# Two condition units ahead of the last opening weights, half of an output projection plain, one condition unit moved behind the branch weights

### What does this kernel compute?

```python
cs = jax.nn.silu(c)
mod = (cs @ w_cond[l] + b_cond[l]).reshape(b, N_COND, d)
sh1, sc1, g1, sh2, sc2, g2, sh3, sc3, g3 = [mod[:, i, None, :] for i in range(N_COND)]
h = x * (1.0 + sc1) + sh1
x = layer_norm(ALPHA * x + FFN_RES * g1 * swiglu(h, ffn1_w1[l], ffn1_w3[l], ffn1_w2[l]), ...)
h = x * (1.0 + sc2) + sh2
mix = hybrid_mixer(h, positions, w_in[l], ..., w_out[l])
x = layer_norm(ALPHA * x + g2 * mix, ln2_g[l], ln2_b[l])
h = x * (1.0 + sc3) + sh3
x = layer_norm(ALPHA * x + FFN_RES * g3 * swiglu(h, ffn2_w1[l], ffn2_w3[l], ffn2_w2[l]), ...)

# the end of hybrid_mixer
merged = (jax.nn.sigmoid(merge_a) * (attn @ w_branch_attn)
          + jax.nn.sigmoid(merge_c) * (conv @ w_branch_conv))
return merged @ w_out
```

### What does the change do?

The order of the stream in the opening becomes: condition units 6 and 7, then weights 6 and 7 (before: 6, two weights, 7). `FIRST_TILES` follows it: all tiles of the first chunk come before the late tiles of the second, and these go weight by weight. The last two of the four units of the output projection become plain: the second half of the merged tokens is copied to an f32 tile by ScalarE and not split, and TensorE multiplies it with `raw`. One condition unit that followed the first unit of `mc1` follows the last branch weight, `c1`.

```diff
-PLAIN |= set(TAIL)
+PLAIN |= set(TAIL) | set(MIX["out"][2:])
...
-         ("cond", 6), ("weight", 6), ("weight", 7), ("cond", 7)]
+         ("cond", 6), ("cond", 7), ("weight", 6), ("weight", 7)]
...
-                    ("ma0", 1), ("ma1", 0), ("mc0", 0), ("mc1", 0), ("q", 1)):
+                    ("ma0", 1), ("ma1", 0), ("mc0", 0), ("c1", 0), ("q", 1)):
...
-               + [(k, 0, part) for k in range(4, 7) for part in range(2)]
-               + [(k, 1, part) for part in range(2) for k in range(4, 7)]
-               + [(7, j, part) for j in range(2) for part in range(2)],
+               + [(k, 0, part) for k in range(4, 6) for part in range(2)] + [(k, 0, part) for k in range(6, 8) for part in range(2)] + [(k, 1, part) for part in range(2) for k in range(4, 8)],
...
-        mg_a, _ = place("mg_a", [P, KD, P], F32R, gc_at)
-        mg_b, _ = place("mg_b", [P, KD, P], F32R, gch_at)
+        mg_a, o = place("mg_a", [P, KD // 2, P], F32R, gc_at)
+        mg_b, o = place("mg_b", [P, KD // 2, P], F32R, o)
+        merged_t, o = place("merged_t", [P, KD // 2, P], F32, o)
...
                 pe.wait_ge(mg_ready, kh + 1)
-                pe.wait_ge(lo_done, SPLIT_NO[w] + 1)
+                if kh == 0:
+                    pe.wait_ge(lo_done, SPLIT_NO[w] + 1)
+                else:
+                    pe.wait_ge(raw_in[slot], 16 * (s // RAW_SLOTS + 1))
...
+                        cols = slice(kk * NB + c0 % NB, kk * NB + c0 % NB + c1 - c0)
+                        if kh == 0:
+                            mm = products(ps[:, bank, 0:c1 - c0], mg_a[:, kk, :], mg_b[:, kk, :],
+                                          *split_parts(w, cols), kk == 0, False)
+                        else:
+                            mm = pe.matmul(ps[:, bank, 0:c1 - c0], merged_t[:, kk, :],
+                                           raw[:, slot, cols], start=False, stop=(kk == 3))
...
-            read_merged(1, 6)
+            act.wait_ge(mg_ready, 1)
+            read_merged(merged_t, 1, 6, mg_ready)
...
             merge(1, "a1", 2, "c1", 3)
             lows(MIX["out"][1] + 1)
-            split_merged(1, 6)
             norm_coefs(1, 64)
```

More of the change, by code:

```diff
@@ L132 @@
 N_START = 4 * TOGETHER[0]
-START = [("cond", 0), ("cond", 1), ("weight", 0), ("weight", 1), ("cond", 2), ("cond", 3),
-         ("weight", 2), ("weight", 3), ("cond", 4), ("cond", 5), ("weight", 4), ("weight", 5),
-         ("cond", 6), ("weight", 6), ("weight", 7), ("cond", 7)]
+START = [("cond", 0), ("cond", 1), ("weight", 0), ("weight", 1), ("cond", 2), ("cond", 3), ("weight", 2), ("weight", 3), ("cond", 4), ("cond", 5), ("weight", 4), ("weight", 5), ("cond", 6), ("cond", 7), ("weight", 6), ("weight", 7)]
 def stream_order():
@@ L319, in encoder_block @@
         sig_c, _ = place("sig_c", [P, D], F32, t2_at)
-        mg_a, _ = place("mg_a", [P, KD, P], F32R, gc_at)
-        mg_b, _ = place("mg_b", [P, KD, P], F32R, gch_at)
+        mg_a, o = place("mg_a", [P, KD // 2, P], F32R, gc_at)
+        mg_b, o = place("mg_b", [P, KD // 2, P], F32R, o)
+        merged_t, o = place("merged_t", [P, KD // 2, P], F32, o)
+        assert o <= late
         mg, _ = place("mg", [P, D], F32, late)
@@ L799, in out_unit @@
                 w = MIX["out"][i]
+                s = PLACE[("weight", w)]
+                slot = s % RAW_SLOTS
                 pe.wait_ge(mg_ready, kh + 1)
-                pe.wait_ge(lo_done, SPLIT_NO[w] + 1)
+                if kh == 0:
+                    pe.wait_ge(lo_done, SPLIT_NO[w] + 1)
+                else:
+                    pe.wait_ge(raw_in[slot], 16 * (s // RAW_SLOTS + 1))
                 for c0, c1, bank in Y_PARTS[1][:1] if n == 0 else Y_PARTS[1][1:]:
                     for kk in range(4):
[L804 to L807, removed]
+                        cols = slice(kk * NB + c0 % NB, kk * NB + c0 % NB + c1 - c0)
[5 more added lines that the diff above has]
+                                           raw[:, slot, cols], start=False, stop=(kk == 3))
                     if i == 3 and c1 < D:
@@ L1085, in _, with read_merged @@
             read_gate_row(1)
-            def read_merged(n, bank):
+            def read_merged(dst, n, bank, done):
                 act.wait_ge(mg_turned, n + 1)
-                copy(mg_a[:, 4 * n:4 * n + 4, :], ps[:, bank, :].rearrange("p (i t) -> p i t", i=4))\
-                    .then_inc(mg_hi, 1)
+                copy(dst[:, :, :], ps[:, bank, :].rearrange("p (i t) -> p i t", i=4)).then_inc(done, 1)
             highs(MIX["a1"][-1] + 1 + AHEAD)
-            read_merged(0, 0)
+            read_merged(mg_a, 0, 0, mg_hi)
             highs(MIX["out"][0] + 1 + AHEAD)
-            read_merged(1, 6)
+            act.wait_ge(mg_ready, 1)
+            read_merged(merged_t, 1, 6, mg_ready)
             highs(MIX["out"][-1] + 1 + AHEAD)
@@ L1520, in merge @@
                 dve.tensor_tensor(mg[:, cols], mg[:, cols], mg_t[:, :], ALU.add).then_inc(mg_done, 1)
[L1522 to L1526, removed]
             lows(MIX["c1"][-1] + 1)
@@ L1530, in _ @@
             lows(MIX["out"][0] + 1)
-            split_merged(0, 0)
+            dve.wait_ge(mg_hi, 1)
+            dve.tensor_tensor(mg_b[:, :, :], ps[:, 0, :].rearrange("p (i t) -> p i t", i=4),
+                              mg_a[:, :, :].bitcast(F32), ALU.subtract).then_inc(mg_ready, 1)
             merge(1, "a1", 2, "c1", 3)
             lows(MIX["out"][1] + 1)
-            split_merged(1, 6)
             norm_coefs(1, 64)
```

### What did one profiled run look like?

One profiled execution on the slowest core, in us unless ns is written; L12 is line 12 of the kernel. 1 busy time (PEld: TensorE's weight loads), 2 busy tenths in 40 slices (PEclk: granted clock), 3 DMA queues, 4 the chain that ended last, 5 costly groups with the idle time before them and its releaser, 6 DMA issues.

```text
span 428.3 us, 4643 instructions; the slowest of 8 cores (419.5 to 428.3 us)
## 1 busy us (share of the span) xinstructions
PE 387.1 (90%) x1784; PEld 297.1 (69%) x1784; DVE 347.1 (81%) x444; ACT 222.5 (52%) x246; POOL 1.4 (0%) x6
## 2 busy tenths in 40 slices
PE   6869699999999999979989999759889999989992
PEld 4647478768888888958458754448755788868982
DVE  4487777799888888884889789677868889898876
ACT  3634447754435446542564156377428768567620
POOL 0000000000000000000000000000000000000000
PEclk9989789999999999998999999898999999999998
DMA  7999997999999999997999999999998999999971
GB/s 182 326 330 339 334 337 236 306 331 334 340 335 340 341 341 331 340 343 251 301 330 333 337 341 340 340 340 329 318 344 288 285 335 346 347 340 343 352 254 49
DMA packets 20728, 134.94 MB, mean 315 GB/s; under 512 B 2337, under 2 KB 4001, under 8 KB 4706
## 3 DMA queue, kind: packets, MB, share of 16 engines
q1 hardware_dynamic: 20562, 134.65, 94.4%
q10 hardware_dynamic: 144, 0.00, 0.0%
HBM read 134.12 MB, written 0.52 MB: 314 GB/s over the span
## 4 chain that ended last, share of the span: by engine, by line
PE 59%; DVE 19%; DMA 14%; ACT 5%; issue 2%; SPq 0%; DVEq 0%; ACTq 0%
PE ps L447 14%; PE ps L448 13%; PE ps L449 13%; DMA raw<-stream 12%; DVE w_lo L1151 8%; PE ps L454 5%; PE ps L453 5%; DVE raw L1137 5%; DMA xm<-x_main 2%; ACT w_hi L845 2%; PE ps L466 2%; PE ps L575 2%; PE ps L556 1%; PE ps L519 1%; ACT hi_start L845 1%
## 5 line engine op out<-in xcount | busy, mean ns | idle before, releaser
L1151 DVE TENSOR_TENSOR w_lo<-raw,w_hi 128x2048 fp32r<-128x2048 f32 x73 | 165.5, 2287 | 29.8 <-ACT w_hi L845 29.7
L845 ACT ACTIVATE w_hi<-raw 128x2048 fp32r<-128x2048 f32 x73 | 137.6, 1914 | 59.9 <-DMA raw<-stream 58.7
L1137 DVE SCALAR_TENSOR_TENSOR raw<-raw,silu_c 128x1024 f32<-128x1024 f32 x72 | 84.8, 1216 | 6.0 <-DMA raw<-stream 6.0
L447 PE MATMUL ps<-w_hi,h_a 128*128 128x512 f32 (+1 forms) x200 | 77.3, 386 | 12.5 <-DVE w_lo L1151 11.4
L449 PE MATMUL ps<-w_lo,h_a 128*128 128x512 f32 (+1 forms) x216 | 81.4, 377 | 0.0
L448 PE MATMUL ps<-w_hi,h_b 128*128 128x512 f32 (+1 forms) x200 | 74.8, 374 | 0.0
L447 PEld LDWEIGHTS ps<-w_hi,h_a 128*128 128x128 f32 x200 | 38.1, 190 | 24.2 <-issue 10.1
L449 PEld LDWEIGHTS ps<-w_lo,h_a 128*128 128x128 f32 x216 | 41.8, 194 | 7.6
L454 PE MATMUL ps<-w_lo,h_a 128*128 128x512 f32 (+1 forms) x120 | 45.0, 375 | 0.0
L466 PE MATMUL ps<-raw,h_full 128*128 128x512 f32 x96 | 42.5, 595 | 0.9 <-ACT h_full L954 0.9
L448 PEld LDWEIGHTS ps<-w_hi,h_b 128*128 128x128 f32 x200 | 38.4, 192 | 5.9 <-issue 0.2
(11 more groups left out here) (210 smaller groups left out, 429.2 us busy)
## 6 DMA issues: line engine op xcount, KB each, us to landing
raw<-stream SPq DMA_DIRECT2D x125, 1024.0 KB, 15.5
raw<-stream SPq DMA_DIRECT2D x6, 256.0 KB, 13.2
xm<-x_main SPq DMA_DIRECT2D x1, 512.0 KB, 10.5
raw<-stream SPq DMA_DIRECT2D x1, 512.0 KB, 14.6
out<-xm SPq DMA_DIRECT2D x2, 256.0 KB, 2.1
pre<-x_halo SPq DMA_DIRECT2D x1, 256.0 KB, 11.7
tab<-table SPq DMA_DIRECT2D x1, 151.5 KB, 2.6
pos_i<-pos ACTq DMA_DIRECT2D x1, 1.0 KB, 2.2
```

The source lines that it names most:

```text
L447: pe.matmul(dst, a, hi, start=first, stop=False)
L845: act.activation(hi_tile(SPLIT[split]), raw[:, s % RAW_SLOTS, :], ACT.Copy)\
L1137: dve.scalar_tensor_tensor(out=row, in0=row, scalar=1.0, in1=silu_c[:, :], op0=ALU.mult, op1=ALU.mult, accum_out=mod[:, v, k:k + 1]).then_ ...
L1151: dve.tensor_tensor(w_lo[:, slot, :], raw[:, slot, :], hi_tile(w).bitcast(F32), ALU.subtract)\
```

### How fast was the old version?

| | before |
|---|---|
| time, median of 3 runs | 430.02 us (428.28 to 431.37) |
| profiled execution | 430.04 us |
| its span on the slowest core | 428.3 us (all cores: 419.5 to 428.3) |
| TensorE busy | 387.1 us (90%) |
| VectorE busy | 347.1 us (81%) |
| ScalarE busy | 222.5 us (52%) |
| moved by DMA | 134.94 MB, mean 315 GB/s |
| chain that ended last | TensorE 59%, VectorE 19%, DMA 14%, ScalarE 5% |

### What did the forecast say?

The stream of weights and condition units was taken to bound the kernel almost everywhere, at 330 to 346 GB/s. From 430.0 us, 3.0 us (opening) and 1.5 us (mixer) were subtracted, giving 425.5 us, range 422.5 to 428.5.

### What happened to the run time?

New time over old: 0.993, so faster.

| | before | after |
|---|---|---|
| time, median of 22 runs each | 431.0 us | 427.3 us |
| ratio after / before, undisturbed executions | | 0.993 (95% interval 0.9911 to 0.9948) |
| span of the profiled execution, slowest core | 428.3 us | 424.3 us |
| spans of all cores | 419.5 to 428.3 us | 419.7 to 424.3 us |
| mean span of the eight cores | 423.4 us | 422.2 us |

In part of the executions, in all 26 of the opening's part alone, some pairs of cores run at a granted clock of 0.81 from the start of the second feed-forward network on and end some 11 us later, so ratios are taken over the others, and the experiments also compare the spans of undisturbed cores, those that kept their clock. The change makes the kernel 0.7% faster, some 3.0 us, where the medians of all runs differ by 3.7 us.

What follows compares the result with a forecast made beforehand.

Steps and rivals of the forecast that it cites:

- the sum: Whole kernel: opening's 3.0 us and mixer's 1.5 us, both taken in full from 430.0 us, giving 425.5 us.
- The opening's term: At 187 to 192 us, TensorE's wait for the first feed-forward network's last weight shortens: 2.5 to 3.5 us gained.
- The mixer's term: Mixer: moved condition unit keeps about 1 us; with the plain output units, second norm about 1.5 us forward.
- The forecast's way to a slower kernel: Moved unit and plain products hold second norm 3 us longer, opening's lead spent in full ring: about 433 us; slower 0.04.
- the forecast's 2.2 us: Mixer's output projection: TensorE's wait for a low part, 2.2 us, goes when units become plain.

### Why was the prediction right, and what it mis-sized?

The time was forecast at 425.5 us with 422.5 to 428.5 us, from 430.0 us; measured were medians of 427.3 us against 431.0 us, and 0.7% or 3.0 us less over the executions in which every core kept its clock. Direction, place and range were right, and the sum of 4.5 us was too large by half.

**The main cause.** The larger part of the gain, some two thirds by estimate, comes from the order of the opening, and the rest from the mixer. Before, weights 4 to 7 of the opening could only be closed once the last condition unit had been multiplied, at 62.4 us, behind two low parts, so their slots came free late and close together and the stream ran dry: 224 to 313 GB/s on the eight cores from 60 to 72 us, 271 GB/s in the mean. With both condition units in front, the last is multiplied at 55.5 us and the stream runs at 326 to 335 GB/s. With this reorder alone the stream keeps 332 to 346 GB/s on all cores; with the rest of the change alone it falls to 233 to 317 GB/s as before. TensorE does not feel the stop when it happens. It feels it at 187 to 192 us, where it waited for the last weight of the first feed-forward network (busy 2.4 of 5 us, after the change 4.6). With the reorder alone that wait is 0.4 us on all eight cores; with the rest of the change alone it is 0.4 to 2.1 us.

**The opening's term held on the slowest core, in part by luck.** It had been forecast at 2.5 to 3.5 us, as a shorter wait of TensorE. The chain of the slowest core enters the mixer 3.4 us earlier, 201.45 against 204.81 us. Of this the wait gave 2.2 us (2.6 to 0.4 us); another 1.7 us came from TensorE's clock, which before fell to its lower level behind that wait and after did not, and for which the forecast had no term. The latest core's first norm comes 2.2 us earlier (200.9 against 203.1 us), the eight cores' in the mean only 1.8 us (199.0 against 200.8 us), both under the forecast. The stop was not the same on all cores: with the opening of before and the rest of the change, cores at 233 and 235 GB/s began the first norm at 203.5 and 202.2 us, one at 317 GB/s at 196.5 us. Since the time is that of the slowest core, the change pays mostly by bringing the latest cores in. In two later series, on two chips, single cores that kept their clock took, with the opening's order alone, 0.9 and 1.5 us less in the mean and 1.7 and 3.2 us less at the 90th percentile; with the whole change, on the second of them, 1.9 and 4.4 us less. With the mixer's part alone, on the first of them, it was 0.6 and 1.2 us.

**The mixer's term held to the second norm.** One condition unit behind the branch weights, and no low parts ahead of the last two output units, had been counted as 1.5 us. From the first norm to the second the kernels with this part took 109.7 to 111.2 us, those without it 110.6 to 111.8 us, about 1.2 us less in the means of four each. Compared side by side on one chip, the whole change took 0.7 us less there than the kernel before, and 1.6 and 1.7 us less than the reordered opening alone, with the whole and with a shortened stream. VectorE does multiply the moved unit between the two merges (2.3 us in the chain), as forecast.

**The step that was mis-sized is the sum.** It carried both leads to the end at full value and put the loss in the last stage at nothing. That stage, from the second norm to the end, grew: 110.7 us before, 111.8 to 112.0 us with the whole change. There TensorE needs what the stream has not brought yet: on the slowest core transfers of the stream enter the chain that ended last twice, where before there were none. With 4 MB taken out of the stream in this stage the growth was gone (110.5 us in the profiled execution; over all cores that kept their clock the difference was 0.6 us). So the stream took back up to some 1.3 us, about as much as the mixer's part had won. On the mean core of the profiled executions the account is 1.8 us at the first norm, 0.7 us in the mixer and 1.3 us lost at the end, together 1.2 us. On the slowest cores it is 3.4 us, 4.2 us (115.4 against 111.2 us) and 3.6 us lost (109.8 against 113.4 us), together 4.0 us. Of those 3.6 us, 1.5 us are TensorE's waits for low parts (3.0 to 4.5 us) and 1.7 us a fall of the clock that the slowest core of before did not have. The measured 3.0 us lie between the two. With the mixer's part alone the kernel had a ratio of 0.9964 (0.9926 to 1.0002), so its own gain is not clear of zero.

**What did not happen.** The forecast's way to a slower kernel was that the lead of the opening would be spent in a full ring while the moved unit and the longer plain products held the second norm. The second norm was not held: its last transpose came some 2.5 us earlier in the mean (310.15 against 312.61 us), and the plain unit (3.45 us on TensorE, against 2.9 us for twelve split products, 308.19 to 311.06 us) took 0.6 us more. Against that a wait went, but a smaller one than the forecast's 2.2 us: that is VectorE's time for the low part, and TensorE stood idle for 0.8 us of it.

**How fast the stream ran.** With the reordered opening the stream runs at 326 to 346 GB/s on each of eight cores over the 12 us from 60 us on; the kernel before ran at 331 to 343 GB/s in slices 8 to 17 of its page, so I read a stop as hardly made up for. The page "HBM Reference" of the Trainium skill, section "Specifications (TRN2)", gives about 358 GB/s as each core's share when both cores of a domain stream; the traces here stay 3 to 9% under it over these 12 us, and single windows of 5 us reach it (359 GB/s at 187 to 192 us before).

**What stays open.** The opening's order alone has no usable time of its own here; its share of the gain rests on the spans of single cores, whose means have a standard error of 0.2 to 0.3 us. The mixer's two moves, the plain units and the moved condition unit, were not run apart, nor was the order of the stream without the tile order that follows it. Why the stop of the stream differed so much between cores that run the same program was not tried.

### What carries over to other kernels?

In a ring of buffers, look for the unit that must come before several others can be closed, and send it ahead of them: one late small unit kept four slots shut, and the engine that seemed busy through the stop paid for it 120 us later. A gain read from the slowest core of one execution is not the gain of the program; read the same mark on all cores, since the time is that of the latest. And count a lead only up to the next stage that is held by something else: here about as much as the mixer's part had won on a mean core (some 1.2 us) was lost to the stream in the stage behind it.

### What did the runs show of the hardware?

The same short wait does not cost the same on all cores. With the change and 4 MB less of the stream at the end, TensorE waits once for 2.0 us near 368 us on every core. Windows of 365 to 370 and 370 to 375 us on two cores, the first one (its next window at a granted clock of 0.67) and the fifth (at 1.00):

```profile
365.00:370.00 5.00, 3.76 (x17) 2.79 (x15) 4.96 (x7) 4.37 (x3) 0.00 (x0) 1.00 0.92 351
370.00:375.00 5.00, 4.21 (x17) 3.81 (x18) 5.00 (x4) 1.91 (x1) 0.00 (x0) 0.67 1.01 352
```

```profile
365.00:370.00 5.00, 2.97 (x14) 2.17 (x13) 5.00 (x6) 4.62 (x3) 0.00 (x0) 1.00 1.00 354
370.00:375.00 5.00, 5.00 (x36) 4.61 (x35) 5.00 (x4) 0.00 (x0) 0.00 (x0) 1.00 0.99 336
```

The 0.67 is the mean of a window in which the clock stands at 0.50, its lower level of 1.2 GHz, for some 3.3 us, and at 1.00, 2.4 GHz, for the rest. The four cores whose clock fell there took 111.3 to 111.4 us from the second norm to the end, the four whose clock stayed 109.7 to 109.8 us. The 1.6 us between them is more than half of what the whole change brought. The kernel before shows the same at the end of its first feed-forward network: behind waits of 1.7, 2.4 and 2.6 us the clock fell on three cores, and behind waits of 2.5 and 2.7 us on two others it did not.
